# One w_ada item moved behind the convolution, one more given to TensorE's column groups

## The edit

The item `early[3]` (quarter 3 of third 1) moves in the order of loads from before block CB to behind the last block of w_in, ahead of `attn_out`, and in VectorE's program from behind the rotation of q to behind the convolution, where `late[0]` was. The late items follow it: two lie in the loop of merges as before, two behind it. Its partial has a place of its own in `tmp`, and TensorE sums it in the middle of the output projection with quarter 3 of third 2; the first 12 columns of third 1 are summed and kept where all 16 were. In layer 0 item 1 of the next layer's third 0 goes to TensorE's column groups, so that these have three items there, and VectorE has one of that third, behind `update_x(0)`.

```diff
@@ -139,14 +139,15 @@
     early = ada(1)
     late = ada(2) + (ada(0, layer + 1) if layer + 1 < DEPTH else [])
     items = ada(0) if layer == 0 else []
-    items += [("in", "KVI"), early[0], ("in", "Q"), early[1], early[2], ("in", "CA"), early[3]]
+    items += [("in", "KVI"), early[0], ("in", "Q"), early[1], early[2], ("in", "CA")]
     items += [("in", b) for b in BLOCKS[3:]]
-    items += [late[0], ("attn_out",), ("conv_out",)] + late[1:4] + [("out", 0), ("out", 1)] + late[4:]
+    items += [early[3], ("attn_out",), late[0], ("conv_out",)] + late[1:4] + [("out", 0), ("out", 1)] + late[4:]
     return items
 
 
-PE_ADA = [("ada", 0, 0, 0), ("ada", 0, 0, 1), ("ada", 0, 0, 2), ("ada", 0, 0, 3), ("ada", 1, 0, 2), ("ada", 1, 0, 3)]
-ADA_BANKS = (0, 1, 0, 1, 4, 6)
+PE_ADA = [("ada", 0, 0, 0), ("ada", 0, 0, 1), ("ada", 0, 0, 2), ("ada", 0, 0, 3), ("ada", 1, 0, 1), ("ada", 1, 0, 2),
+          ("ada", 1, 0, 3)]
+ADA_BANKS = (0, 1, 0, 1, 5, 4, 6)
 QUAD = 32
 
 
@@ -269,6 +270,7 @@
 
         partial_first = mix("gates")[:, DC * T:].rearrange("p (i n) -> p i n", i=4)
         partial_early = mix("gates")[:, DC * T:].rearrange("p (i n) -> p i n", i=4)
+        partial_last = mix("tmp")[:, D // 2:D]
         partial_late = mix("turned")[:, 0:8 * T].rearrange("p (i n) -> p i n", i=4)
         partial_next = mix("probsT").rearrange("p (i n) -> p i n", i=4)
 
@@ -582,9 +584,10 @@
                         pe.wait_ge(*(s.pe_ada_kept if who == "PE alone" else s.ada_used).at(nth))
                         for i in range(4):
                             n = column + 4 * quarter + i
-                            last = mm_halves(ps[:, bank, n:n + 1], partial[:, quarter, i * P:(i + 1) * P], ones[:, 0:1],
+                            src = partial_last if which[2:] == (1, 3) else partial[:, quarter, :]
+                            last = mm_halves(ps[:, bank, n:n + 1], src[:, i * P:(i + 1) * P], ones[:, 0:1],
                                              start=True, stop=True)
-                    if 3 in quarters:
+                    if quarters[-1] == (2 if third == 1 and len(quarters) == 3 else 3):
                         last.then_inc(s.mod_summed.sem, 1)
 
                 def whole_ada_item(which):
@@ -675,7 +678,7 @@
                 index_unit(1)
                 run_pieces(4)
                 pe.wait_ge(*s.index_kept.at(2))
-                sum_modulation(6, partial_early, l, 1)
+                sum_modulation(6, partial_early, l, 1, (0, 1, 2))
                 attention_unit(0, 0)
                 run_piece()
                 pe.wait_ge(*s.att_masked.at(1))
@@ -765,6 +768,7 @@
                 for n in range(DC):
                     if n == 4:
                         sum_modulation(4, partial_late, l, 2, (3,))
+                        sum_modulation(4, None, l, 1, (3,), column=4)
                     if n % 4 == 0:
                         wt = item(DC)
                     for c in range(DC):
@@ -784,6 +788,7 @@
                 if l + 1 < DEPTH:
                     whole_ada_item(PE_ADA[4])
                     whole_ada_item(PE_ADA[5])
+                    whole_ada_item(PE_ADA[6])
                 else:
                     keep_warm(18)
                 pe.wait_ge(route_in[l], 16 * N_ROUTE)
@@ -990,7 +995,7 @@
                 pool.dma_start(b_route[:, l, GROUPS:], w["b_router"][l:l + 1, :].to_broadcast([P, NE])).then_inc(route_in[l], 16)
 
                 pool.wait_ge(*s.ssq_ready.at(2))
-                pool.wait_ge(*s.mod_summed.at(2 + (l == 0) + (l + 1 < DEPTH)))
+                pool.wait_ge(*s.mod_summed.at(3 + (l == 0) + (l + 1 < DEPTH)))
                 pool.memset(sorted_x[:, :, PAIRS:PADDED], 0.0).then_inc(s.tail_zero.sem, 1)
 
 
@@ -1046,7 +1051,7 @@
                     act.wait_ge(*s.ssq_ready.at(n))
                     activate(std[:, :], ps[:, 7, 0:T], ACT.Sqrt, bias=eps, scale=1.0 / D).then_inc(s.std_ready.sem, 1)
                     if l == 0:
-                        for nth in range(4) if n == 1 else (4, 5):
+                        for nth in range(4) if n == 1 else (4, 5, 6):
                             keep_ada(nth)
                     act.wait_ge(*s.gain_ready.at(n))
                     for c in range(DC // 2):
@@ -1265,13 +1270,13 @@
                 own = [i for i, (who, _) in enumerate(users) if who == "DVE"]
                 at = Place()
 
-                def ada_item(partial):
+                def ada_item(partial=None):
 
                     i = own[at.item]
                     at.item += 1
                     dve.wait_ge(item_in[l][i % NITEM], 16 * (i // NITEM + 1))
                     wt = item_slot(l, i).rearrange("p (c n) -> p c n", c=DC)
-                    acc = partial[:, mixer_items(l)[i][3], :]
+                    acc = partial_last if partial is None else partial[:, mixer_items(l)[i][3], :]
                     do(ts(acc, wt[:, 0, :], silu_c[:, 0, 0:1], None, ALU.mult))
                     for c in range(1, DC - 1):
                         do(stt(out=acc, in0=wt[:, c, :], scalar=silu_c[:, c, 0:1], in1=acc,
@@ -1279,11 +1284,12 @@
                     stt(out=acc, in0=wt[:, DC - 1, :], scalar=silu_c[:, DC - 1, 0:1], in1=acc,
                         op0=ALU.mult, op1=ALU.add).then_inc(s.ada_used.sem, 1)
 
-                def keep_modulation(ml, third, bank, nth, column=0):
+                def keep_modulation(ml, third, bank, nth, column=0, part=(0, 16)):
 
                     dve.wait_ge(*s.mod_summed.at(nth))
-                    a, b = 16 * third, 16 * third + 16
-                    do(tt(mod[:, ml, a:b], ps[:, bank, column:column + 16], row(ml, "b_ada")[:, a:b], ALU.add))
+                    a, b = 16 * third + part[0], 16 * third + part[1]
+                    do(tt(mod[:, ml, a:b], ps[:, bank, column + part[0]:column + part[1]], row(ml, "b_ada")[:, a:b],
+                          ALU.add))
 
                 def gains(n, scale, g):
                     return stt(out=gain[:, l, n, :], in0=modulation(l, scale), scalar=1.0, in1=row(l, g),
@@ -1361,7 +1367,6 @@
                       qk_gain[:, l, 0:1, :].unsqueeze(1).to_broadcast([P, TC, HEADS, HD]), ALU.mult))
                 rotate(qr, qk, cos_h, sin_h, HEADS + 1, HD // 2)
                 v.tensor_copy(qr[:, :, HEADS + 1, :], qr[:, :, HEADS, :]).then_inc(s.q_rotated.sem, 1)
-                ada_item(partial_early)
 
                 def add_index(t, heads):
 
@@ -1445,7 +1450,7 @@
                 dve.wait_ge(*s.index_kept.at(2))
                 add_index(1, range(IH))
                 select(1)
-                keep_modulation(l, 1, 6, summed + 1)
+                keep_modulation(l, 1, 6, summed + 1, part=(0, 12))
                 mask(0)
                 mask(1)
                 convolve(0, 12)
@@ -1465,7 +1470,7 @@
                 sync()
 
 
-                ada_item(partial_late)
+                ada_item()
                 dve.wait_ge(*s.mean_ready.at(1))
                 dve.wait_ge(*s.conv_ready.at(1))
                 stt(out=cb, in0=ps[:, 7, 0:T].unsqueeze(1).to_broadcast([P, CC, T]), scalar=-1.0 / CH, in1=ca,
@@ -1512,13 +1517,12 @@
                     ins.then_inc(s.x_ready.sem, 1)
 
                 ada_item(partial_late)
+                ada_item(partial_late)
+                update_x(0)
                 if l + 1 < DEPTH:
                     ada_item(partial_next)
-                    update_x(0)
-                    ada_item(partial_next)
-                else:
-                    update_x(0)
-                keep_modulation(l, 2, 4, summed + 2)
+                keep_modulation(l, 2, 4, summed + 3)
+                keep_modulation(l, 1, 4, summed + 3, column=4, part=(12, 16))
                 gains(1, SCALE2, "g_norm2").then_inc(s.gain_ready.sem, 1)
                 update_x(1)
                 if l + 1 < DEPTH:
@@ -1582,7 +1586,7 @@
                 do(v.tensor_tensor_scan(start, ones[:, 0:NE], count_sb, 0.0, ALU.mult, ALU.add))
                 ts(flag[0:1, l:l + 1], best[0:1, 0:1], float(BLK), None, ALU.is_gt).then_inc(s.flag_ready.sem, 1)
                 if l + 1 < DEPTH:
-                    keep_modulation(l + 1, 0, 7, summed + 3)
+                    keep_modulation(l + 1, 0, 7, summed + 4)
                 do(tt(start, start, count_sb, ALU.subtract))
                 do(tt(place, ps[:, 5, 0:2 * NE].rearrange("p (t e) -> p t e", t=TC),
                       start.unsqueeze(1).to_broadcast([P, TC, NE]), ALU.add))
```

## What the kernel has to compute

```python
for l in range(DEPTH):                      # DEPTH = 2
    mod = jax.nn.silu(c) @ w_ada[l] + b_ada[l]
    shift1, scale1, gate1, shift2, scale2, gate2 = jnp.split(mod, N_MOD, axis=-1)

    h = rms_norm(x, g_norm1[l]) * (1.0 + scale1[:, None]) + shift1[:, None]
    u = h @ w_in[l]
    ca, cb, uq, uk, uv, uiq, uik, uiw, ug = jnp.split(u, split_at, axis=-1)
    y_conv = conformer_conv(ca, cb, ...)    # 31 taps, layer norm, silu, @ w_conv_out
    y_attn = dsa_attention(q, k, uv, iq, ik, uiw, w_attn_out[l])   # top 64 keys by index score
    gates = jax.nn.sigmoid(ug.reshape(B, L, N_BRANCH, D))
    merged = (gates[:, :, 0] * y_conv + gates[:, :, 1] * y_attn) @ w_out[l]
    x = x + gate1[:, None] * merged

    h2 = rms_norm(x, g_norm2[l]) * (1.0 + scale2[:, None]) + shift2[:, None]
    x = x + gate2[:, None] * hierarchical_moe(h2, ...)   # 32 experts, 2 a token
```

## The kernel as it stood

| what | value |
|---|---|
| median of 3 runs | 984.1 us (981.22 to 985.11) |
| profiled execution, its own time | 988.57 us |
| its span | 986.8 us |
| TensorE (PE) busy | 913.4 us, 93% |
| VectorE (DVE) busy | 470.8 us, 48% |
| ScalarE (ACT) busy | 224.9 us, 23% |
| DMA | 305.89 MB, mean 310 GB/s |
| items on VectorE (line 1277) | 81.2 us for 108 multiply-adds, 752 ns each |
| convolution on VectorE (line 1419) | 92.3 us for 232, 477 ns each |
| output projection on TensorE (line 773) | 57.2 us for 256, 382 ns each |

### Its profile

The page is one execution under the profiler, slowest core; times in us unless marked ns, Lnnn a source line. Parts: engine busy times, 40 slices in busy tenths (PEclk is TensorE's granted clock), DMA queues, the critical chain, the costliest instruction groups (busy, mean ns, idle before and its releaser), DMA issues.

```text
span 986.8 us, 14551 instructions
## 1 busy us (share of the span) xinstructions
PE 913.4 (93%) x5948; PEld 623.5 (63%) x5948; DVE 470.8 (48%) x1049; ACT 224.9 (23%) x433; POOL 9.9 (1%) x21
## 2 busy tenths in 40 slices
PE   4899999799799999998889999979988999999886
PEld 3458888687765555544474888868886555555445
DVE  0378899796441111111158689989364111111113
ACT  2102332201311122221231133321032222211113
POOL 1000100000000000000000001000000000000000
PEclk9999999999799999999999999999989999999999
DMA  9999522479959999999984944242965999999961
GB/s 287 407 408 406 193 94 102 169 267 421 398 214 404 424 423 425 424 422 425 415 331 169 346 175 171 86 151 105 408 276 199 382 424 425 422 425 425 423 285 44
DMA packets 85831, 305.89 MB, mean 310 GB/s; under 512 B 4240, under 2 KB 6912, under 8 KB 69376
## 3 DMA queue, kind: packets, MB, share of 16 engines
q1 hardware_dynamic: 85344, 304.44, 77.3%
q0 software_dynamic: 416, 0.46, 0.6%
HBM read 303.84 MB, written 1.05 MB: 309 GB/s over the span
## 4 chain that ended last, share of the span: by engine, by line
PE 68%; DMA 12%; DVE 10%; SPq 5%; ACT 2%; issue 2%; DVEq 0%; ACTq 0%
PE ps L848 18%; PE ps L550 16%; DMA space<-in_w_up 9%; PE ps L863 9%; PE ps L505 6%; PE ps L773 5%; DVE space L1277 3%; SPq L475 3%; PE ps L573 3%; DVE space L1419 3%; DMA space<-in_w_in 2%; PE ps L638 2%; PE ps L827 2%; PE ps L954 1%; PE ps L496 1%
## 5 line engine op out<-in xcount | busy, mean ns | idle before, releaser
L848 PE MATMUL ps<-space,hT 128*64 128x256 f32 x2048 | 240.1, 388 | 16.9 <-DMA space<-in_w_up 12.8
L848 PEld LDWEIGHTS ps<-space,hT 128*64 128x64 f32 x2048 | 145.4, 139 | 95.3 <-DMA space<-in_w_up 16.0
L550 PE MATMUL ps<-hT,space 128*128 128x256 f32 x768 | 170.5, 380 | 1.8 <-DMA space<-in_w_in 1.8
L550 PEld LDWEIGHTS ps<-hT,space 128*128 128x128 f32 x768 | 144.2, 190 | 24.2 <-ACT space L1023 2.6
L863 PE MATMUL ps<-space,rstd 128*64 128x512 f32 x512 | 124.0, 605 | 0.0
L505 PEld LDWEIGHTS ps<-const,space 128*128 128x128 f32 (+1 forms) x564 | 61.5, 143 | 97.5 <-issue 86.1
L1654 DVE COPY space<-ps 128x256 f32<-128x256 f32 x64 | 27.2, 424 | 198.7 <-PE ps L848 198.7
L505 PE MATMUL ps<-const,space 128*128 128x128 f32 (+1 forms) x564 | 95.6, 291 | 19.2 <-DMA space<-in_conv_w 9.4
L1144 ACT COPY space<-ps 128x512 f32 x64 | 37.7, 589 | 285.6 <-PE ps L505 285.6
L1419 DVE SCALAR_TENSOR_TENSOR space<-space,taps 128x256 f32<-128x256 f32 x232 | 92.3, 477 | 0.0
L1277 DVE SCALAR_TENSOR_TENSOR space<-space,silu_c 128x512 f32<-128x512 f32 x108 | 81.2, 752 | 3.8
(11 more groups left out here) (178 smaller groups left out, 737.0 us busy)
## 6 DMA issues: line engine op xcount, KB each, us to landing
space<-in_w_gate SPq DMA_DIRECT2D x64, 1024.0 KB, 17.2
space<-in_w_up SPq DMA_DIRECT2D x64, 1024.0 KB, 18.9
space<-in_w_down SPq DMA_DIRECT2D x64, 1024.0 KB, 20.5
space<-in_w_ada SPq DMA_DIRECT2D x24, 2048.0 KB, 14.2
space<-in_w_in SPq DMA_DIRECT2D x14, 2048.0 KB, 18.4
space<-in_w_out SPq DMA_DIRECT2D x4, 2048.0 KB, 7.7
space<-in_w_attn_out SPq DMA_DIRECT2D x2, 2048.0 KB, 9.5
space<-in_w_conv_out SPq DMA_DIRECT2D x2, 2048.0 KB, 8.5
```

What stands on the lines that cost most here:

```text
L550: last = mm(ps[:, bank + n // 2, (n % 2) * T:(n % 2 + 1) * T], piece.item[:, c, n * P:(n + 1) * P], hT[:, c, :], start=c == 0, stop=c == D ...
L848: last = mm(ps[g * BLK:(g + 1) * BLK, 0, 0:FE], xe[:, buffer, c, :], wt[g][:, c, :], start=c == 0, stop=c == DC - 1)
```

## A guess before measuring

It took VectorE and TensorE handing work over in order as the bound, with room in DMA. 2 x (9.0 + 0.6 - 0.5) + 1.8 = 20.0 us, plus 1.5 for the clock, gave 1005.5 us, range 1000 to 1010.

## Timing with the edit

Slower: a run takes 2.5% more time than it did.

| what | before | after |
|---|---|---|
| median | 982.88 us (981.22 to 985.11, 4 runs) | 1008.91 us (1008.66 to 1011.51, 4 runs) |
| ratio after to before | | 1.0251, 95% interval 1.0226 to 1.0275 |
| profiled execution, own time | 988.57 us | 1011.51 us |
| its span | 986.8 us | 1009.7 us |
| PE busy | 913.4 us | 916.7 us |

The change made the kernel about 25 us slower. VectorE has 5.0 us less to do in the whole span, and TensorE 3.3 us more: the loss is mostly waiting, with some slower matmuls behind it.

A forecast was written before the change was run, and what follows sets the result against it.

The forecast's parts named there:

- step 3: Behind TensorE's wait ahead of the output projection: a lower granted clock for a while, estimated at 1.5 us in all.
- step 5: Experts: full buffers, so their stream shifts with the start; counter-case: stream sets the end, time stays at 985 us.
- Step 1: Ahead of the convolution: removing 5.9 us of VectorE work only widens its gap; the shorter TensorE sum gains about 0.5 us.
- Step 2: Output projection: TensorE idles some 10 us for quarter 2 of third 2; first half ends 9.0 us later in each layer.
- sums in mid-projection: Middle of the output projection: TensorE's sum of the moved quarter there adds 0.6 us a layer.
- Step 4: Layer 0, behind the sum of squares: a third column-group item holds up ScalarE's scaling, 5.5 us for 3.64: +1.8 us.

## Review

### Why the prediction was right, and where its sizes were off

The kernel became 25 us slower (ratio 1.0251, 1.0226 to 1.0275; median 1008.91 us), where 1005.5 us was forecast, in a range of 1000 to 1010; the time lies near the upper end of it. The forecast started from 984.1 us, 1.2 above the median of 982.9 in the comparison, so it fell 4.6 us short of the rise of 26.0 us: 2.5 of that are the clock (step 3), and the other 2.1 lie in no stage named here (step 5).

**The main cause.** In TensorE's program the sum over quarters 0, 1 and 2 of third 2 stands ahead of the output projection, and the change left it there, while every late item of VectorE moved back by one place. Quarter 2 came to be worked off behind the last merge, and TensorE stood idle for 9.71 us in each layer with the projection behind the sum in its queue. With quarter 2's sum alone taken to the middle of the projection, the kernel took 988.8 us instead of 1008.9. And the kernel before the change, with nothing altered but a sum that waits in the same way (9.25 us), took 1004.65 us instead of 983.5. The Trainium skill, page "TensorE: Matmul & The Clock Gate", section "Step-by-step: what each phase is for", says: "The MATMULs themselves stay in program order". By that rule a short sum can hold up the whole projection, which doesn't need it; the trace agrees, since no matmul of the projection ran between the two sums at 208.69 and 219.51 us.

**Step 1: the item taken from in front of the convolution gives nothing back.** Right. VectorE waited there for ScalarE's index scores; the wait grew from 3.56 to 11.25 us. From the scores to the third merge the kernel gained 0.45 us in layer 0 and 0.47 in layer 1, where 0.5 was forecast for the sum of three quarters instead of four.

**Step 2: the first half of the projection ends 9.0 us later in each layer.** The mechanism was right. From the third merge to the sum of squares the time grew by 11.76 us in layer 0 and 11.29 in layer 1. Less 0.47 for the sums in mid-projection (forecast 0.6) and less the clock's part below (2.2 and 1.8 us), that is 9.0 us a layer. It is more than the 5.9 us of an item because TensorE had done 12 records of the projection (2.6 us) ahead of the last merge, and the sum of quarter 2 as well (0.5 us); both now stand behind the item.

**Step 3: the clock costs 1.5 us in all. This term was too small.** The wait was priced with a guess. Measured: in the first 4.5 us behind it the granted clock was 0.50, the first half of the projection took 15.94 and 15.46 us where 14.08 is its time at 1.00, and the sum of quarter 2 took 1.02 us where the same 16 records take 0.63 at 1.00: 1.86 + 1.38 + 2 x 0.39 = 4.0 us. With the wait filled by 38 matmuls of no use the clock stayed at 1.00, the half took 14.08 us, and the two layers gave back 2.24 and 1.76 us, again 4.0. The Trainium skill, page "TensorE: Matmul & The Clock Gate", section "What's actually happening", has two levels of the clock, 1.2 GHz when the engine has been idle and 2.4 GHz when it has been busy; the trace agrees, as the stretch right behind the wait shows 0.50 and what follows 0.99 to 1.00. The price could have been read from the kernel before. Its chain of work has this piece at the start of the kernel, in a stretch with a mean granted clock of 0.68:

```profile
19.38 5.41 PE ps L638 x16
```

The same 16 records of the norm's sum took 3.62 us at full clock (at 238.59 us), so one cold restart cost 1.8 us there, and the change brings two: 3.6 us, against 4.0 measured.

**Step 4: the third column-group item adds 1.8 us in layer 0.** Right: the delay grew from 12.68 us at the sum of squares to 14.40 at ScalarE's scaling (260.72 instead of 246.32 us), so 1.7 us. It stands on the chain only because ScalarE copies the three results ahead of the scaling, in its own order.

**Step 5: the experts' stream doesn't take the delay back.** Right. The expert buffers were full ahead of the experts (0 GB/s in a stretch of 7 us in either kernel). The delay was 14.4 us at ScalarE's scaling in layer 0 and 13.1 us behind its experts; the 1.3 us came back in the routing in front of them, not in their stream (30.4 us at a mean granted clock of 0.83 instead of 31.9 us at 0.73).

**The sum.** The two stages, the third column-group item and the shorter sum of step 1 in two layers make 11.76 + 11.29 + 1.72 - 0.92 = 23.9 us. Between the two spans it was 22.9 us: 1.37 us more ahead of layer 0's index scores, 1.3 less in the routing of layer 0, and 1.0 less behind layer 1's sum of squares. Between the medians it was 26.0 us, 2.1 more than the sum. The same reckoning for the four kernels of the experiments misses their medians by between 2.4 us too much and 4.4 us too little, so what lies outside these stages isn't explained to better than that.

**The rivals.** That it is the work itself, because VectorE has 5.9 us more to do behind the convolution, wherever TensorE sums, doesn't hold: with quarter 2 summed in mid-projection these items lie behind the last merge beside TensorE's matmuls, and the stage was 0.9 us longer than before, not 5.9 or more. That only the place behind the last merge harms doesn't hold either: with the item inside the loop of merges the kernel still took 1005.6 us.

### What to carry to other kernels

When an item moves back in one engine's order, look in the programs of the other engines for every wait that counts it or one behind it: here one unchanged line of TensorE's asked for "the third late item", and with the change that item was ready 10.5 us later (219.4 instead of 208.0 us, less the 0.9 us by which the whole stage had shifted). A small piece of work that nothing needs at once belongs behind the large one in an in-order queue, and a sum can stand as late as its reader allows. Idle time of TensorE can cost more than its length, here 2.2 and 1.8 us more: add the slow stretch behind it, priced from a cold start in the same trace, and take work from in front of a gap only if the gap's own releaser comes earlier too.

### What the runs showed of the hardware

A wait of 9.7 us lowered the granted clock already during the wait (mean 0.75 over 208.7 to 219.5 us) and for the first 4.5 us behind it (0.50); the surcharge was 2.2 us in layer 0 and 1.8 in layer 1 of the same execution, with the same wait. With a wait of 9.25 us put into the kernel before, the whole projection took 29.32 and 30.88 us in the two layers, 1.2 and 2.7 us above twice the 14.08 us of a half at 1.00; the granted clock of the first 4.5 to 4.7 us was 0.67 in the one and 0.50 in the other. Matmuls on unused data through the wait kept it at 1.00, and the kernel got faster by them (1000.9 instead of 1008.9 us, of which 4.0 us lie in the filled stages). In the routing stage ahead of the experts the mean granted clock was between 0.73 and 0.87 in four traces, and the stretch from layer 0's sum of squares to the second part of the sort took from 34.7 to 41.2 us in six (40.4 in the kernel before, 40.6 in the kernel after); such a spread is larger than the third column-group item, and is why that item was read from the trace and not from medians.
